# Experts of a two-layer trunk: weights split in two parts on the whole array, or plain float32 on quarters of it

### What does this kernel compute?

```python
def _moe(xn, router, w_gu, w_down):          # xn: 256 x 1024
    logits = (xn @ router).astype(jnp.float32)
    top_v, top_i = lax.top_k(logits, TOP_K)  # 2 of 8
    w = jax.nn.softmax(top_v, axis=-1)
    gates = jnp.sum(w[..., None] * jax.nn.one_hot(top_i, N_EXPERTS, dtype=jnp.float32), axis=-2)
    y = jnp.zeros_like(xn)
    for e in range(N_EXPERTS):
        y = y + gates[..., e:e + 1].astype(xn.dtype) * _swiglu(xn, w_gu[e], w_down[e])
    return y

def _swiglu(xn, w_gu, w_down):               # 1024 x 7168, 3584 x 1024
    gate, up = jnp.split(xn @ w_gu, 2, axis=-1)
    return (jax.nn.silu(gate) * up) @ w_down
```

### What was edited?

The split parts leave the expert stage: weights and tokens are multiplied as they are, in float32. A job holds up to 96 tokens (up to three rounds of eight jobs, by the fullest expert), in three groups of 32. A product has 32 tokens stationary and writes 32 partitions of its output, so that four products stand on four quarters of the array; two groups of tokens share one pair of output banks, the third has a bank of its own. The 3584 hidden columns fall into two blocks, of 2048 and of 1536. Each unit is loaded by one transfer into a ring of 12 buffers, six of which were the split parts' space, and a buffer is free when TensorE has used it. A job has 46 units, 16 of them of 768 KB. The next expert's first block is worked on before the job's own last down units. ScalarE and VectorE only copy out, and form the hidden values. The choosing of tokens at the start and the order of the last products change in keeping.

```diff
-JU = 42
-J6 = JU // RAW
-NPAIR = 4
+JU = 46
 WIDE = 1024
 
 
-G_AT, U_AT, D_AT = (0, 8, 20, 32), (4, 12, 24, 34), (16, 28, 36, 40)
-GU_UNITS, D_UNITS = (4, 4, 4, 2), (4, 4, 4, 2)
-T_AT = (11, 23, 33, 38)
-TOK_AFTER = 38
-TOK_LOAD_AT, FIRST_TOK_LOAD_AT = 10, 20
-FIRST_RANKS_AT, FIRST_ROWS_AT, FIRST_EXP_AT, FIRST_SILU_AT = 2, 5, 1, 2
-ROWS = 2 * NE * P
-MSPL = 4
-MLEAD = MSPL - 1
-ADD_AT = (14, 17, 21, 25)
-LAST_AT = (4, 8)
+CAP = 96
+G0, U0 = 8, 8
+ROUNDS = 3
+ROWS = ROUNDS * NE * CAP
+SPILL = (NE - 1) * CAP
+SLOTS = 12
+B0, B1 = 4 * 512, 4 * 384
+PRO = 16
...
-        def moe_slot(g):
-            s = (ring_slot(U_MOE), ring_slot(U_MOE + 1), ring_slot(U_MOE + 2), SPL)[g % MSPL]
-            if s < SPL:
-                return w_hi[:, s, :], w_lo[:, s, :]
-            return alt_parts[:, 0:UW], alt_parts[:, UW:2 * UW]
-
+        raw_next = U_MOE % RAW
+        ring = [raw[:, (raw_next + n) % RAW, :] for n in range(RAW)] + [ext[:, (n % 2) * SPL + n // 2, :] for n in range(2 * SPL)]
+
+
+        def opening_fill(g):
+            return ring[g % SLOTS], slot_full[g % SLOTS], 16 * (g // SLOTS + 1)
+
+        def job_fill(j, k):
+            q = (4 + k) % SLOTS
+            opening = 2 if q < PRO - SLOTS else 1
+            per_job = len([n for n in range(JU) if (4 + n) % SLOTS == q])
+            return ring[q], slot_full[q], 16 * per_job * j + 16 * (opening + k // SLOTS + 1)
+
+        def used_of_job(j, k):
+            return U_MOE + PRO + JU * j + k
...
+            def fill(slot, e, part, k):
+                dst, full, _ = slot
+                if part in ("g0", "u0"):
+                    lo = 0 if part == "g0" else D_EXP
+                    sp.dma_start(dst[:, 0:B0], e_gu[e][:, k, lo:lo + B0]).then_inc(full, 16)
+                elif part in ("g1", "u1"):
+                    lo = B0 if part == "g1" else D_EXP + B0
+                    sp.dma_start(dst[:, 0:B1], e_gu[e][:, k, lo:lo + B1]).then_inc(full, 16)
+                elif part == "d0":
+                    sp.dma_start(dst, e_dn0[e][:, k, :]).then_inc(full, 16)
+                else:
+                    sp.dma_start(dst.rearrange("p (r n) -> p r n", r=2), e_dn1[e][:, k, :, :]).then_inc(full, 16)
+
+            def part_of(k):
+                for part, first, n in (("g1", 0, 8), ("u1", 8, 8), ("d0", 16, 8), ("g0", 24, 8), ("u0", 32, 8), ("d1", 40, 6)):
+                    if first <= k < first + n:
+                        return part, k - first
+
+            def job(j, e, e_next, opening=False):
+                for k in range(JU):
+                    if opening and k < SLOTS:
+                        sp.wait_ge(unit_used, U_MOE + 4 + k + 1)
+                    elif k >= SLOTS:
+                        sp.wait_ge(unit_used, used_of_job(j, k - SLOTS + 1))
+                    else:
+                        sp.wait_ge(unit_used, used_of_job(j, (k - 10 if k < 10 else k - 22) + 1))
+                    part, n = part_of(k)
+                    fill(job_fill(j, k), e_next if part in ("g0", "u0") else e, part, n)
...
+            def expert_silu(b, n, used):
+                act.wait_ge(unit_used, used)
+                a.activation(ab_view(silu_ab, n), ab_view(gate_ab, n), ACT.Silu)
+                a.activation(silu_c[:, 0:n], gate_c[:, 0:n], ACT.Silu).then_inc(e_silu, 1)
+
+            def copy_hT(b, n, src_ab):
+                act.wait_ge(e_T, b + 1)
+                if n == 512:
+                    a.activation(hT0ab[:], src_ab[:], ACT.Copy).then_inc(e_hTa, 1)
+                else:
+                    a.activation(hT1ab[:].rearrange("p (b n) -> p b n", b=2), ab_view(src_ab, n), ACT.Copy).then_inc(e_hTa, 1)
...
+            def expert_hid(b, n, used):
+                dve.wait_ge(unit_used, used)
+                v.tensor_tensor(ab_view(hid_ab, n), ab_view(silu_ab, n), ab_view(up_ab, n), ALU.mult)
+                v.tensor_tensor(hid_c[:, 0:n], silu_c[:, 0:n], up_c[:, 0:n], ALU.mult).then_inc(e_h, 1)
+
+            def copy_hT(b, n, src_c):
+                dve.wait_ge(e_T, b + 1)
+                v.tensor_copy((hT0c if n == 512 else hT1c)[:, 0:n], src_c[:, 0:n]).then_inc(e_hTc, 1)
...
+            def gate_up(fill, k, n, ab, c, before_c=None):
+
+                w, full, count = fill
+                pe.wait_ge(full, count)
+                for pair in range(2):
+                    for t in range(4):
+                        at = (2 * pair + t // 2) * n
+                        t_.matmul(ab[32 * t:32 * t + 32, 512 * pair:512 * pair + n], tokT[:, k, 32 * (t % 2):32 * (t % 2) + 32],
+                                  w[:, at:at + n], start=k == 0, stop=k == KD - 1)
+                if before_c:
+                    before_c()
+                for t in range(4):
+                    last = t_.matmul(c[32 * t:32 * t + 32, 0:n], tokT[:, k, 64:CAP], w[:, t * n:t * n + n],
+                                     start=k == 0, stop=k == KD - 1)
                 last.then_inc(unit_used, 1)
...
+            def down(fill, block, u, start, stop):
+
+                w, full, count = fill
+                pe.wait_ge(full, count)
+                for r in range(2):
+                    ab, at, _, _ = hidden_of(block, u, r)
+                    for t in range(4):
+                        lo = r * D + (t // 2) * HALF
+                        t_.matmul(y_ab_ps[32 * t:32 * t + 32, :], ab[:, at + 32 * (t % 2):at + 32 * (t % 2) + 32], w[:, lo:lo + HALF],
+                                  start=start and r == 0, stop=stop and r == 1)
+                for t in range(4):
+                    r, half = t // 2, t % 2
+                    _, _, c, at = hidden_of(block, u, r)
+                    lo = r * D + half * HALF
+                    last = t_.matmul(y_c_ps[32 * t:32 * t + 32, :], c[:, at:at + 32], w[:, lo:lo + HALF], start=start, stop=stop)
...
+            def job(j, opening=False):
+
+                if opening:
+                    pe.wait_ge(e_silu, 1)
+                else:
+                    pe.wait_ge(e_hTa, 2 * j + 1)
+                    pe.wait_ge(e_hTc, 2 * j + 1)
+                for k in range(8):
+                    if opening and k == 2:
+                        hidden_T(0, banks2[3], up_c)
+                    gate_up(job_fill(j, k), k, 384, gate_ab, gate_c)
+                if opening:
+                    pe.wait_ge(e_hTc, 1)
+                pe.wait_ge(e_h, 2 * j + 1)
+                for k in range(8):
+                    gate_up(job_fill(j, 8 + k), k, 384, up_ab, up_c)
+                if opening:
+                    pe.wait_ge(e_hTa, 1)
+                else:
+                    pe.wait_ge(y_free_a, j)
+                    pe.wait_ge(y_free_d, j)
+                for u in range(8):
+                    if u == 2:
+                        hidden_T1(2 * j + 1)
+                        tokens_T(j + 1)
+                    down(job_fill(j, 16 + u), 0, u, u == 0, False)
+                pe.wait_ge(e_hTa, 2 * j + 2)
+                pe.wait_ge(e_hTc, 2 * j + 2)
+                pe.wait_ge(tok_act, j + 5)
+                pe.wait_ge(tok_dve, j + 5)
+                for k in range(8):
+                    gate_up(job_fill(j, 24 + k), k, 512, gate_ab, gate_c)
+                pe.wait_ge(e_h, 2 * j + 2)
+                for k in range(8):
+                    gate_up(job_fill(j, 32 + k), k, 512, up_ab, up_c)
+                for u in range(6):
+                    if u == 2:
+                        hidden_T(2 * j + 2, gate_ab, gate_c)
+                    down(job_fill(j, 40 + u), 1, u, False, u == 5)
```

More of the change, by code:

```diff
@@ L88, in yoco_kernel @@
         raw = sb("raw", [P, RAW, UW])
[L89 to L92, removed]
+        with ExitStack() as dense:
+            w_hi = sb("w_hi", [P, SPL, UW], f32r, dense)
+            w_lo = sb("w_lo", [P, SPL, UW], f32r, dense)
+            act_parts = sb("act_parts", [P, KD * 2 * T], f32r, dense)
+            alt_parts = sb("alt_parts", [P, KD * 2 * T], f32r, dense)
+        ext = sb("ext", [P, 2 * SPL, UW])
+        x_rs = sb("x_rs", [P, NT, D])
+        tokT = sb("tokT", [P, KD, CAP])
+        hT1ab = sb("hT1ab", [P, 2 * 384])
+        hT1c = sb("hT1c", [P, 384])
+        sb("pad_src", [P, 128])
+        hT0ab = sb("hT0ab", [P, WIDE])
+        hT0c = sb("hT0c", [P, 512])
+        y_hi = sb("y_hi", [P, D], f32r)
+        y_lo = sb("y_lo", [P, D], f32r)
+        sb("pad_hid", [P, 512])
         act_hi, act_lo, alt_hi, alt_lo = (tile[:].rearrange("p (k h n) -> p k h n", k=KD, h=2)[:, :, h, :]
                                           for tile in (act_parts, alt_parts) for h in range(2))
-        moe_act_hi, moe_act_lo, moe_alt_hi, moe_alt_lo = (tile[:, h * KD * T:(h + 1) * KD * T].rearrange("p (k n) -> p k n", k=KD)
-                                                          for tile in (act_parts, alt_parts) for h in range(2))
         x = sb("x", [P, NT, D])
@@ L312, in _ @@
                 load(U_O + c, 0, HALF, square(w_o, c % 2, c // 2))
[L314 to L324, removed]
@@ new lines, in _ @@
```

(206 more changed lines are left out.)

408 lines of the change are left out of this document (127 added, 281 removed).

### What does the profiler show before the change?

How to read it: one execution, slowest core, us unless ns; L and a number is a source line. 1 busy time by engine, 2 the same in 40 slices (tenths; PEclk the granted TensorE clock), 3 DMA queues, 4 the chain that set the end, 5 groups by cost and what they waited for, 6 DMA issues and landing times.

```text
span 1388.0 us, 18768 instructions
## 1 busy us (share of the span) xinstructions
PE 1373.1 (99%) x6887; PEld 1158.1 (83%) x6887; DVE 1143.5 (82%) x933; ACT 946.2 (68%) x775; POOL 65.8 (5%) x88
## 2 busy tenths in 40 slices
PE   8999999999999999999999999999999999999997
PEld 7988888888888888888888888888888888888885
DVE  6886655767669988889888898888889889898996
ACT  5855444554657777777777777777777777777774
POOL 2002000011003300000000000000000000003000
PEclk9999999999999999999999999999999999999999
DMA  9557965659345999999999999999999999999992
GB/s 346 174 176 284 337 197 190 208 187 387 106 171 213 408 419 378 408 368 380 378 394 377 360 407 367 370 398 394 368 371 400 368 350 420 379 366 384 422 385 96
DMA packets 148059, 454.20 MB, mean 327 GB/s; under 512 B 7560, under 2 KB 50672, under 8 KB 133648
## 3 DMA queue, kind: packets, MB, share of 16 engines
q1 hardware_dynamic: 139648, 423.65, 80.5%
q0 software_dynamic: 6144, 22.12, 4.2%
q10 hardware_dynamic: 2192, 7.39, 1.3%
HBM read 429.54 MB, written 23.59 MB: 326 GB/s over the span
## 4 chain that ended last, share of the span: by engine, by line
PE 98%; DVE 1%; ACT 0%; DMA 0%; issue 0%; ACTq 0%; DVEq 0%; POOLq 0%; POOL 0%
PE bank L1437 27%; PE bank L1439 27%; PE bank L1438 27%; PE bank L1471 7%; PE bank L1470 3%; PE bank L1859 2%; PE bank L1551 0%; PE bank L1474 0%; PE bank L1867 0%; PE bank L1728 0%; PE bank L1702 0%; DMA rows<-in_lru_lambda 0%; PE bank L1674 0%; PE bank L1509 0%; PE bank L1528 0%; PE bank L1784 0%
## 5 line engine op out<-in xcount | busy, mean ns | idle before, releaser
L1310 DVE TENSOR_TENSOR w_lo<-raw,w_hi 128x2048 fp32r<-128x2048 f32 x249 | 566.7, 2291 | 70.4 <-ACT w_hi L747 68.8
L747 ACT ACTIVATE w_hi<-raw 128x2048 fp32r<-128x2048 f32 x249 | 475.5, 1918 | 141.2 <-PE bank L1439 134.5
L1437 PE MATMUL bank<-w_hi,act_parts 128*128 128x512 f32 (+1 forms) x736 | 286.1, 389 | 0.0
L1439 PE MATMUL bank<-w_hi,act_parts 128*128 128x512 f32 (+1 forms) x736 | 285.1, 387 | 0.0
L1438 PE MATMUL bank<-w_lo,act_parts 128*128 128x512 f32 (+1 forms) x736 | 284.6, 387 | 0.0
L1310 DVE TENSOR_TENSOR alt_parts<-raw,alt_parts 128x2048 fp32r<-128x2048 f32 x84 | 192.4, 2290 | 34.0 <-ACT alt_parts L747 33.0
L747 ACT ACTIVATE alt_parts<-raw 128x2048 fp32r<-128x2048 f32 x84 | 161.1, 1917 | 43.3 <-PE bank L1439 41.0
L836 DVE TENSOR_TENSOR w_lo<-raw,w_hi 128x2048 fp32r<-128x2048 f32 x64 | 146.4, 2290 | 51.8 <-ACT w_hi L458 51.6
L1439 PEld LDWEIGHTS bank<-w_hi,act_parts 128*128 128x128 f32 x736 | 138.2, 188 | 28.3
L1437 PEld LDWEIGHTS bank<-w_hi,act_parts 128*128 128x128 f32 x736 | 138.4, 188 | 27.7 <-DVE act_parts L1302 0.2
L1438 PEld LDWEIGHTS bank<-w_lo,act_parts 128*128 128x128 f32 x736 | 138.3, 188 | 27.8
(11 more groups left out here) (319 smaller groups left out, 1828.7 us busy)
## 6 DMA issues: line engine op xcount, KB each, us to landing
raw<-in_moe_w_gu SPq DMA_DIRECT2D x224, 1024.0 KB, 7.3
raw<-in_moe_w_down SPq DMA_DIRECT2D x112, 1024.0 KB, 7.8
raw<-in_mlp_w_gu SPq DMA_DIRECT2D x22, 1024.0 KB, 5.0
raw<-in_mlp_w_down SPq DMA_DIRECT2D x11, 1024.0 KB, 5.1
raw<-in_lru_w_in SPq DMA_DIRECT2D x8, 1024.0 KB, 10.6
tok_rows<-zeros POOLq DMA_DIRECT2D x16, 512.0 KB, 11.3
raw<-in_w_kvf SPq DMA_DIRECT2D x8, 1024.0 KB, 5.3
raw<-in_fox_w_qg SPq DMA_DIRECT2D x8, 1024.0 KB, 5.3
```

Of the source, the lines that this page charges most:

```text
L747: a.activation(moe_slot(g)[0], raw[:, u % RAW, :], ACT.Copy).then_inc(hi_done, 1)
L1310: v.tensor_tensor(lo, raw[:, u % RAW, :], hi.bitcast(f32), ALU.subtract).then_inc(lo_done, 1)
L1437: t_.matmul(dst, l_lo, r_hi, start=start, stop=False)
L1439: return t_.matmul(dst, l_hi, r_hi, start=False, stop=stop)
```

### What were the times without the change?

| what | before |
|---|---|
| runs, median | 1390.4 us |
| profiled execution, its span | 1388.0 us |
| TensorE products, busy | 1373.1 us (99%), 6887 instructions |
| TensorE weight loads, busy | 1158.1 us (83%) |
| VectorE, ScalarE busy | 1143.5 us (82%), 946.2 us (68%) |
| chain that ended last | TensorE 98%, VectorE 1% |
| HBM read | 429.54 MB, 326 GB/s over the span |
| loads of expert weights | 224 + 112 of 1024 KB, 7.3 and 7.8 us from issue to landing |
| moved in the 40 slices, GB/s, slices 15 to 39 | 419 378 408 368 380 378 394 377 360 407 367 370 398 394 368 371 400 368 350 420 379 366 384 422 385 |

### Faster or slower?

The edit saved 3.8% of the run time.

The kernel takes 1336.8 us after the change (median of 4 runs, 1336.63 to 1338.45) against 1390.4 us before; the ratio is 0.9618, with a 95% interval of 0.9604 to 0.9631. It is 53.7 us faster.

A forecast was written before the change was run, and what follows sets the result against it. TensorE was taken to bound the expert stage: 863 us of products plus 33 us of transposes is 896 us; with half of today's loss about 918 us, so 1363 us in all, range 1335 to 1430.

The forecast's parts named there:

- the passes cancel: Expert products: float32 needs four passes for one, four quarters at once return to 0.214 us each; 4032 x 0.214 = 863 us.
- the splitting and the loads: Expert stage: splitting on ScalarE and VectorE goes, off the path; loads of 352 MB need about 840 us and don't bind.
- The open point, more than 96 tokens for one expert: Expert stage: an expert with over 96 tokens would add eight jobs; no row showed the counts, the mean is 64.
- the loss that stays: Between expert products after the change: half of today's loss of about 45 us kept, giving a stage of about 918 us.
- the price of a pass: Expert products on TensorE: a pass over 512 columns needs 0.214 us, as 256 columns more cost 107 ns.
- transposes and turns: Expert stage after the change: 232 transposes at 0.14 us, 33 us.
- a stage before: Expert stage before the change: 4032 products and 280 transposes take about 945 us of the span.
- today's loss: Between expert products before the change: about 45 us of the stage, at 0.225 us a product against 0.214 us a pass.
- the reason for it: Expert products: the loss can go because longer passes on four quarters leave more time for weight loads.
- The other side: Expert products: quarters overlap no better than halves, a tenth lost, 982 us, kernel 1427 us; slower was given 0.34.

### Why was the prediction right in direction and forecast half the gain?

**The main cause.** The expert stage is bound by TensorE, and the change leaves its passes as they were (a pass is the moving columns running through the array once, 512 columns at 2.4 GHz in 0.2133 us). What it takes away is a loss between products: a split product (float32r, one pass) started every 0.2267 us, 13.4 ns lost, 4032 times; in plain float32 four records of two passes each, one on every quarter, start together every 0.4292 us for 0.4267 us, 2.5 ns lost for two passes. That is 914 us of products before and 866 us after, 48 of the 54.6 us that the stage fell. With bf16 products of the same count, shape, order and waits in the kernel before, a product started every 0.2158 us and the kernel took 1345.3 us for 1389.5 us: the loss goes with the type of the product and is worth 44 us. What in TensorE makes it stays open, also whether it is the type itself or the bytes read for a column, half as many in bf16. The Trainium skill ("TensorE: Matmul & The Clock Gate", Back-to-back issue gap) gives 2.5 ns beyond the columns for an isolated gap; the bf16 and float32 records, though in long rows, agree with it, the float32r products, 13.4 ns, do not.

**Right: the passes cancel.** The prediction said that float32 needs four passes in place of one, and that four quarters at once bring that back to the old sum. They do: a round of four records on the quarters took 0.4292 us for two passes of 0.2133 us. With one float32 product on the whole array in place of three split ones the kernel before took 1627.8 us, 0.4293 us for each record of two passes; the quarters are what makes float32 affordable.

**Right: the splitting and the loads are not on the path.** With the splitting of the weights cut to 16 of 2048 columns, VectorE fell from 176.61 to 28.78 us in a window of 200 us and the kernel took 1389.7 us, no change. After the change the loads run at 393 to 410 GB/s and TensorE is still busy in all of each inner window. The open point, more than 96 tokens for one expert, did not arise: the line of the first four-product rounds has 1056 + 992 records of 512 columns, those of eight jobs (8 x 16 units x 16).

**Mis-sized: the loss that stays.** The prediction kept half of the loss, 22 us on 896 us, and no row of the kernel before stood behind the half. The 866 us measured for the products are 6 us above their passes (4032 x 0.2133 = 860 us). This term, 22 us forecast and 6 us measured, is most of the distance between 1363 and 1336.8 us. The rest is the price of a pass, 0.214 us from two mean durations where 0.2133 us holds, 3 us on the sum; 29 us of transposes and turns in place of 33 us (there are 224 transposes, not 232, and eight in a row took 1.11 us, one every 0.119 us and not 0.14); and a stage before of 949 us, not 945. For the same reasons today's loss was read too low, 45 us for 4032 x 13.4 ns = 54 us.

**Wrong: the reason for it.** The prediction let the loss shrink because longer passes on four quarters leave more time for weight loads. That the loss went all the same is in part luck: it went with the type. With every four quarter products of the kernel after replaced by one on the whole array, the passes being equal, it took 1333.1 us and a record started every 0.4291 us: for float32 the quarters hide nothing. Nor is it the time that a pass leaves for the load. The recurrent gates' float32 records, in the kernel before, have 0.213 us of passes and a load of 0.19 us, both as a split product has, and start every 0.216 us, 3 ns lost. Nor did a shorter load help split products: with 96 stationary columns the split products' load fell from 0.19 to 0.16 us, and a product started every 0.2300 us, later than with 128; the kernel took 1400.7 us.

**The other side, that quarters might overlap poorly, did not come.** The prediction gave it 1427 us, from one burst of eight half-array records that ran 0.70 us for an ideal of 0.64 us. Such a burst is mostly beginning and end; in a steady row the overlap is complete, 0.4292 us for a round of four. The better row for the loss stood in the same trace: the recurrent gates' float32 products on the whole array, eight records of 256 columns in 1.89 us, (1.89 - 0.38) / 7 = 0.216 us each for two passes that together need 0.213 us, near split products of 256 columns, which take eighteen steps from 39.76 to 41.92 us, one every 0.120 us for a pass of 0.107 us:

```profile
39.76 0.28 PE L1438 MATMUL bank<-act_parts,w_hi 128*128 128x256 f32 x1
39.88 0.28 PE L1439 MATMUL bank<-act_parts,w_hi 128*128 128x256 f32 x1
40.00 0.28 PE L1437 MATMUL bank<-act_parts,w_lo 128*128 128x256 f32 x1
...
41.92 0.28 PE L1438 MATMUL bank<-act_parts,w_hi 128*128 128x256 f32 x1
```

Read as starts and not as durations, these rows show both losses, 3 and 13 ns, before the change is made.

**What quarters cost.** Turning from quarters to the whole array for the transposes and back is not free: from the start of the last products of a down unit, over twelve transposes, to the start of the next unit the timeline has 2.61 us on the quarters (680.84 to 683.45 us) and 2.28 us where the down units ran on the whole array (682.20 to 684.48 us):

```profile
680.84 1.04 PE L1878 MATMUL bank<-ext,hT1c 128*32 128x512 f32 x8
681.81 1.22 PE L1921 MATMUL bank<-ident,hid_ab 128*128 128x128 f32 x8
682.87 0.64 PE L1925 MATMUL bank<-ident,hid_c 128*128 128x128 f32 x4
683.45 1.06 PE L1872 MATMUL bank<-ext,hT1ab 128*32 128x512 f32 x8
```

```profile
682.20 1.02 PE L1871 MATMUL bank<-ext,hT1c 128*128 128x512 f32 x2
683.06 1.11 PE L1914 MATMUL bank<-ident,hid_ab 128*128 128x128 f32 x8
684.00 0.64 PE L1918 MATMUL bank<-ident,hid_c 128*128 128x128 f32 x4
684.48 1.88 PE L1868 MATMUL bank<-ext,hT1ab 128*128 128x512 f32 x4
```

A second place in each job differs by 0.26 us. Two places in each of eight jobs are by estimate 16 x 0.3 = 5 us, of the order of the 3.7 us between 1336.8 and 1333.1 us. The Trainium skill ("TensorEngine Tiling (Array Packing)", Key Properties) says that a change of the tiling mode drains the engine; these 0.33 and 0.26 us fit that, though no run separates a drain from another cost of the turn.

### What carries over to other kernels?

When TensorE is busy all the time, compare the distance of starts of like products with the columns divided by the granted clock: what is left, times the count, is the most that another type or shape can give, here 13.4 ns x 4032 = 54 us. Price an exchange of types by the starts of a row of such products that already runs in the trace, not by the durations of records or by one short burst. Float32 on quarters can take the place of three split products where the tokens of a job fill three quarters or fewer of the 128 columns, since four passes over 96 are the work of three over 128; on the whole array it cost 238 us here (1627.8 against 1389.8 us).

### What did the runs show of the hardware that was not expected?

- Products in float32r with a stationary load each lose 13.4 ns at 128 stationary columns and 16.7 ns at 96, though the load of 96 is shorter (0.16 for 0.19 us); bf16 (0.2158 us a product) and float32 (0.4291 to 0.4293 us a two-pass record) lose 2.5 ns. At equal load, 0.19 us, and equal passes, 0.213 us, float32 loses 3 ns (0.216 us a record of the recurrent gates).
- Four float32 products on quarters of the array run fully at once: a round of four records takes 0.4292 us, one record on the whole array 0.4291 us for the same two passes.
- With bf16 products VectorE was busy 185 of 200 us with the splitting, so at that rate the splitting would be close to a limit of its own.
